# Hybrid SSD / MoE layer: step products and modulation rows rearranged between the front and the decay stage

### Which function is being tuned?

```python
mod = silu(c) @ w_ada + b_ada                      # 6 x 1024 row values
sh1, sc1, g1, sh2, sc2, g2 = split(mod, 6)
h = layer_norm(x) * (1 + sc1) + sh1                # (2048, 1024)
u = h @ w_in                                       # all projections; 32 of its columns are dt_raw
dt = softplus(dt_raw + dt_bias)                    # (2048, 32 heads)
la = dt * -exp(a_log)
a_cum = cumsum(la, inside each chunk of 64)        # used by the scan through exp(...)
# ... scan, short convolution, gates, out projection, second norm with g1, sh2, sc2,
# ... mixture of 32 experts (top 4), last norm with g2
```

### What was edited?

- A new class `Rows` holds the buffers of the modulation products (three for the weights instead of four, and two PSUM banks for the rows instead of three), and lives over `front` and `decay`.
- Group 2 of the modulation (chunks 16 to 23) moves from the token tiles into `decay`: its first three chunks are loaded at the end of `front`, the other five in `decay`, and TensorE makes all eight after it has turned the heads and ahead of the sums. Group 1 goes among tiles 0 to 10.
- The step products of the first three blocks of 512 tokens are made in `front`, behind the transposes of tiles 6, 10 and 14, with a copy by ScalarE; 384 tokens of the fourth block at the end of `front`, and the last 128 tokens at the start of `decay`.
- The split of the step weights into a high and a low part moves from the start of `decay` into `front`.
- The rows get their bias in one VectorE operation on 128 x 512 that reads PSUM, in place of four ScalarE copies and four GpSimd additions of 1 x 512 a group. The two PSUM banks are first filled with zeros by a matmul each.
- The first weight tile of `project` is loaded at the start of `decay`.

```diff
+class Rows:
...
+        self.wa = [sb(f"w{i}", [P, self.W]) for i in range(3)]
...
+        self.psR = [ps(f"row{i}", [P, BANK]) for i in range(2)]
+        self.psH = ps("heads", [P, BANK])
...
+    def load(self, sp, S, A, i):
+        g, k = i // KD, i % KD
+        wait(sp, self.chunk_done, i - len(self.wa) + 1)
+        apart(sp, S)
+        sp.dma_start(self.wa[i % len(self.wa)][:],
+                     A["w_ada"][k * P:(k + 1) * P, g * self.W:(g + 1) * self.W]).then_inc(self.w_in[i % len(self.wa)], 16)
+
+    def chunk(self, pe, S, i):
+        g, k = i // KD, i % KD
+        pe.wait_ge(self.w_in[i % len(self.wa)], 16 * (i // len(self.wa) + 1))
+        for j in range(self.GROUP):
+            last = pe.matmul(self.strip(self.psR[g % 2], j), S.silu_c[:, k:k + 1],
+                             self.wa[i % len(self.wa)][:, j * BANK:(j + 1) * BANK], start=k == 0, stop=k == KD - 1)
+        last.then_inc(self.chunk_done, 1)
+
+    def add(self, dve, g):
+        dve.wait_ge(self.chunk_done, (g + 1) * KD)
+        dve.tensor_tensor(self.bias[g - 1][:], self.psR[g % 2][:], self.bias[g - 1][:], ALU.add).then_inc(self.row_added, 1)
+
+    def store(self, pool, S, g):
+        pool.wait_ge(self.row_added, g)
+        for j in range(self.GROUP):
+            b = (g - 1) * self.GROUP + j
+            apart(pool, S)
+            pool.dma_start(S.ada_d[0:1, b * BANK:(b + 1) * BANK], self.strip(self.bias[g - 1], j)).then_inc(self.row_out, 16)
+        pool.wait_ge(self.row_out, 16 * self.GROUP * g)
...
+def steps_of(pe, S, M, h_hi, h_lo, cols):
+
+    return product(pe, M.psH[0:HEADS, cols.start % BANK:cols.start % BANK + cols.stop - cols.start],
+                   [lambda k, x=x: x[:, k, :] for x in (M.dt_hi, M.dt_lo)],
+                   [lambda k, x=x: x[:, k, cols] for x in (h_hi, h_lo)], KD)
...
@@ front: order of the chunks, sync
-            return [KD + i for i in range(TT) if i * 3 // 4 == t]
+            return [KD + i for i in range(KD) if i * 3 // 2 == t]
...
+                for i in range(2 * KD, 2 * KD + NWA):
+                    load_w(i)
@@ front: tensor
+                pe.wait_ge(consts, 5)
+                for part in M.psR:
+                    pe.matmul(part[:], kept[:, 0:P], kept[:], start=True, stop=True)
...
                 for t in range(TT):
                     turn(t)
                     for i in chunks_with(t):
-                        chunk(i)
+                        M.chunk(pe, S, i)
+                    for b in range(3):
+                        if t == 4 * b + 6:
+                            pe.wait_ge(dt_split, 1)
+                            pe.wait_ge(split, 4 * (b + 1))
+                            wait(pe, M.heads_kept, b)
+                            steps_of(pe, S, M, h_hi, h_lo, slice(b * BANK, (b + 1) * BANK)).then_inc(M.heads_done, 1)
+                pe.wait_ge(split, TT - 1)
+                pe.wait_ge(M.heads_kept, 3)
+                steps_of(pe, S, M, h_hi, h_lo, slice(3 * BANK, SEQ - P))
@@ front: scalar
+                def keep_heads(b):
+                    act.wait_ge(M.heads_done, b + 1)
+                    if b == 2:
+                        act.wait_ge(bgu_out, 32)
+                    act.copy(M.heads[:, b * BANK:(b + 1) * BANK], M.psH[0:HEADS, :]).then_inc(M.heads_kept, 1)
...
+                    if t == 4:
+                        act.wait_ge(S.dt_in, 48)
+                        act.copy(M.dt_hi[:], S.dt_w).then_inc(dt_rounded, 1)
                     if t >= 2:
                         modulate(t - 2)
-                        for g in range(1, NG):
-                            if (g + 1) * KD - 1 in chunks_with(t - 1):
-                                keep_rows(g)
+                    for b in range(3):
+                        if t == 4 * b + 9:
+                            keep_heads(b)
@@ front: vector
+                    if t == 4:
+                        dve.wait_ge(dt_rounded, 1)
+                        dve.tensor_tensor(M.dt_lo[:], S.dt_w, M.dt_hi[:].bitcast(F32), ALU.subtract).then_inc(dt_split, 1)
+                    if t == 14:
+                        dve.wait_ge(bias_in, 16 * GROUP * (NG - 1))
+                        M.add(dve, 1)
@@ decay
+                sp.dma_start(S.prj_w[:], A["w_in_t"][0:P, :].rearrange("p (k m) -> p k m", k=KD)).then_inc(S.prj_in, 16)
+                for i in range(2 * KD + len(M.wa), 3 * KD):
+                    M.load(sp, S, A, i)
...
-                pe.wait_ge(w_split, 1)
-                for b in range(SEQ // BANK):
-                    product(pe, psAT[:, b * BANK:(b + 1) * BANK], [lambda k, x=x: x[:, k, :] for x in (w_hi, w_lo)],
-                            [lambda k, x=x: x[:, k, b * BANK:(b + 1) * BANK] for x in (h_hi, h_lo)], KD).then_inc(heads_done, 1)
+                steps_of(pe, S, M, h_hi, h_lo, slice(SEQ - P, SEQ)).then_inc(heads_done, 1)
                 for t in range(TT):
                     pe.wait_ge(heads_kept, t * P // BANK + 1)
                     last = pe.transpose(psD[:, t * HEADS:(t + 1) * HEADS], acT[:, t * P:(t + 1) * P], S.ident[0:HEADS, 0:HEADS])
                 last.then_inc(dt_done, 1)
+                for i in range(2 * KD, 3 * KD):
+                    M.chunk(pe, S, i)
                 pe.wait_ge(la_ready, 1)
...
                 chain.step(dve.tensor_tensor(v[:], psE[:], S.acum[:], ALU.subtract))
+                M.add(dve, 2)
+
+            @block.gpsimd
+            def _(pool):
+                M.store(pool, S, 2)
@@ project, whole_tiles: sync
-                load_w(sp, 0)
                 sp.dma_start(sums, S.acum_d).then_inc(sums_in, 16)
```

More of the change, by code:

```diff
@@ L167, in product, with __init__, strip @@
     return last
-def front(nc, A, S, sem, sems, h_hi, h_lo):
+class Rows:
+    GROUP = 4
+    W = GROUP * BANK
+    STRIP = P // GROUP
+    def __init__(self, ctx, nc, sem, sems):
+        sb, ps = stack(ctx, nc, "mod")
+        self.wa = [sb(f"w{i}", [P, self.W]) for i in range(3)]
+        self.bias = [sb(f"bias{g}", [P, BANK]) for g in range(2)]
+        self.heads = sb("heads", [HEADS, SEQ])
+        self.dt_hi, self.dt_lo = (sb(f"dt_{n}", [P, KD, HEADS], F32R) for n in ("hi", "lo"))
+        self.psR = [ps(f"row{i}", [P, BANK]) for i in range(2)]
+        self.psH = ps("heads", [P, BANK])
+        self.w_in = sems("mod_w", len(self.wa))
+        self.chunk_done, self.row_added, self.row_out, self.heads_done, self.heads_kept = (
+            sem(f"mod_{n}") for n in ("chunk", "row_added", "row_out", "heads_done", "heads_kept"))
+    def strip(self, t, j):
+        return t[j * self.STRIP:j * self.STRIP + 1, :]
+    def load(self, sp, S, A, i):
[21 more added lines that the diff above has]
+        pool.wait_ge(self.row_out, 16 * self.GROUP * g)
@@ L174, in front @@
+def steps_of(pe, S, M, h_hi, h_lo, cols):
+    return product(pe, M.psH[0:HEADS, cols.start % BANK:cols.start % BANK + cols.stop - cols.start],
+                   [lambda k, x=x: x[:, k, :] for x in (M.dt_hi, M.dt_lo)],
+                   [lambda k, x=x: x[:, k, cols] for x in (h_hi, h_lo)], KD)
+def front(nc, A, S, sem, sems, M, h_hi, h_lo):
     with ExitStack() as ctx:
@@ L179, in front @@
         NG = 6 * D // W
-        NWA = 4
+        NWA = len(M.wa)
         STRIP = P // GROUP
-        assert (NG - 1) * KD == TT and W == 2 * D
+        assert W == 2 * D and NG == 3
         cT = sb("cT", [P, KD])
@@ L190, in front @@
         ht = [sb(f"h{i}", [P, KD, P]) for i in range(2)]
[L191 to L194, removed]
+        kept = sb("kept", [P, BANK])
+        b_up = M.heads[:, FF:2 * FF]
         psT = [ps(f"t{i}", [P, KD, P]) for i in range(2)]
-        psR = [ps(f"row{i}", [P, BANK]) for i in range(NG)]
         psC = ps("cols", [P, BANK // P, GROUP])
[L198 to L201, removed]
+        x_in = sems("nin_x", R)
+        small_in, col_in, consts, silu_done, first_kept, turned, biased, table, bias_in, bias_zero, plus_one, dt_rounded, dt_split = (
+            sem(f"nin_{n}") for n in ("small", "col", "consts", "silu", "first_kept", "turned", "biased", "table", "bias",
+                                      "bias_zero", "plus_one", "dt_rounded", "dt_split"))
         bgu_in, bgu_plus, bgu_out = sem("nin_bgu_in"), sem("nin_bgu_plus"), sem("nin_bgu_out")
@@ L232, in _ @@
                     load_x(t)
-                sp.dma_start(S.dec_w[:], A["w_dt"].rearrange("p (k n) -> p k n", k=KD)).then_inc(S.dec_in, 16)
-                sp.dma_start(S.dec_bias[:], A["dt_bias"][0].partition_broadcast(P)).then_inc(S.dec_in, 16)
-                sp.dma_start(S.dec_alog[:], A["a_log"][0].partition_broadcast(P)).then_inc(S.dec_in, 16)
+                sp.dma_start(S.dt_w, A["w_dt"].rearrange("p (k n) -> p k n", k=KD)).then_inc(S.dt_in, 16)
+                sp.dma_start(S.dt_bias, A["dt_bias"][0].partition_broadcast(P)).then_inc(S.dt_in, 16)
+                sp.dma_start(S.dt_alog, A["a_log"][0].partition_broadcast(P)).then_inc(S.dt_in, 16)
                 for t in range(TT):
@@ L250, in _ @@
```

(83 more changed lines are left out.)

2 lines of the change are left out of this document (removed).

### What did one profiled run look like?

The page is one execution under the profiler, slowest core; times in us unless marked ns, Lnnn a source line. Parts: engine busy times, 40 slices in busy tenths (PEclk is TensorE's granted clock), DMA queues, the critical chain, the costliest instruction groups (busy, mean ns, idle before and its releaser), DMA issues. The chain is left out here.

```text
span 6119.2 us, 78464 instructions
## 1 busy us (share of the span) xinstructions
PE 5785.5 (95%) x27512; PEld 4699.9 (77%) x27512; DVE 4270.6 (70%) x3430; ACT 3157.2 (52%) x2883; POOL 1033.3 (17%) x751
## 2 busy tenths in 40 slices
PE   5899999998999989998959999999999999999995
PEld 2688888886777768886748888888888888888882
DVE  3333300224566565554779999999999999999996
ACT  5222211003444444442337777777777777777772
POOL 1000000002333320001511111111111111111112
PEclk7899999999999999999969999999999999999997
DMA  5311212113444445554329553315468359532455
GB/s 224 119 72 72 79 72 74 46 41 102 132 137 133 136 159 186 183 187 149 128 117 357 170 187 120 120 31 199 150 218 328 123 210 408 212 93 58 139 189 186
DMA packets 298555, 924.56 MB, mean 151 GB/s; under 512 B 25808, under 2 KB 163280, under 8 KB 260368
## 3 DMA queue, kind: packets, MB, share of 16 engines
q1 hardware_dynamic: 207696, 701.59, 31.1%
q0 software_dynamic: 40800, 170.84, 9.9%
q10 hardware_dynamic: 49920, 50.34, 2.4%
HBM read 744.27 MB, written 178.54 MB: 151 GB/s over the span
## 5 line engine op out<-in xcount | busy, mean ns | idle before, releaser
L2012 DVE TENSOR_TENSOR moe_w_lo<-moe_w_gu,moe_w_hi 128x2048 fp32r<-128x2048 f32 x648 | 1441.0, 2287 | 3.0 <-ACT moe_w_hi L1958 3.0
L1958 ACT CAST moe_w_hi<-moe_w_gu 128x2048 fp32r<-128x2048 f32 x648 | 1238.7, 1912 | 378.0 <-PE moe_ps_gu L1901 191.4
L2018 DVE TENSOR_TENSOR moe_w_lo<-moe_w_dn,moe_w_hi 128x2048 fp32r<-128x2048 f32 x324 | 734.2, 2288 | 31.8 <-ACT moe_w_hi L1968 31.8
L1968 ACT CAST moe_w_hi<-moe_w_dn 128x2048 fp32r<-128x2048 f32 x324 | 620.2, 1915 | 256.2 <-PE moe_ps_gu L1901 256.2
L1901 PE MATMUL moe_ps_gu<-moe_w_hi,moe_hT_hi 128*128 128x512 f32 x2592 | 702.6, 393 | 12.3 <-DVE moe_w_lo L2012 12.3
L166 PE MATMUL prj_ps_p<-h_hi,prj_w_hi 128*128 128x512 f32 x1792 | 698.5, 390 | 15.7 <-DVE prj_w_lo L537 15.7
L166 PE MATMUL prj_ps_p<-h_hi,prj_w_lo 128*128 128x512 f32 x1792 | 698.1, 390 | 0.0
L166 PE MATMUL prj_ps_p<-h_lo,prj_w_hi 128*128 128x512 f32 x1792 | 698.1, 390 | 0.0
L1901 PE MATMUL moe_ps_gu<-moe_w_lo,moe_hT_hi 128*128 128x512 f32 x2592 | 694.4, 390 | 0.0
L1901 PE MATMUL moe_ps_gu<-moe_w_hi,moe_hT_lo 128*128 128x512 f32 x2592 | 694.0, 390 | 0.0
L1901 PEld LDWEIGHTS moe_ps_gu<-moe_w_lo,moe_hT_hi 128*128 128x128 f32 x2592 | 487.8, 188 | 101.8
(11 more groups left out here) (322 smaller groups left out, 9553.2 us busy)
## 6 DMA issues: line engine op xcount, KB each, us to landing
moe_w_gu<-in_w_gu_t SPq DMA_DIRECT2D x128, 2048.0 KB, 11.0
moe_w_dn<-in_w_down_t SPq DMA_DIRECT2D x64, 2048.0 KB, 9.6
rows_scratch<-prj_out POOLq DMA_DIRECT2D x48, 1024.0 KB, 4.4
brn_w<-in_w_branch_t SPq DMA_DIRECT2D x64, 768.0 KB, 6.8
prj_w<-in_w_in_t SPq DMA_DIRECT2D x80, 512.0 KB, 4.3
moe_b_gu<-b_gu_scratch SPq DMA_DIRECT2D x32, 1024.0 KB, 8.8
nin_w<-in_w_ada SPq DMA_DIRECT2D x24, 1024.0 KB, 8.0
rows_scratch<-ssd_out ACTq DMA_DIRECT2D x96, 256.0 KB, 2.9
```

What stands on the lines that cost most here:

```text
L1958: act.copy(w_hi[n % NB][:], raw(w_gu, n)).then_inc(gu_hi, 1)
L1968: act.copy(w_hi[(GU + n) % NB][:], raw(w_dn, n)).then_inc(dn_hi, 1)
L2012: dve.tensor_tensor(w_lo[n % NB][:], raw(w_gu, n), w_hi[n % NB][:].bitcast(F32), ALU.subtract).then_inc(gu_lo, 1)
L2018: dve.tensor_tensor(w_lo[b][:], raw(w_dn, n), w_hi[b][:].bitcast(F32), ALU.subtract).then_inc(dn_lo, 1)
```

### How long did it take before?

| what | value |
|---|---|
| median of three runs | 6113.31 us |
| the profiled execution, own time | 6120.77 us |
| its span in the profile | 6119.2 us |
| mean granted TensorE clock, share of full | 0.969 |
| TensorE busy over the span | 5785.5 us (95%) |
| VectorE / ScalarE / GpSimd busy | 4270.6 (70%) / 3157.2 (52%) / 1033.3 us (17%) |
| DMA engines | 924.56 MB, mean 151 GB/s |

### Faster or slower?

About level: a run takes 0.38% less time than it did.

The kernel after takes 6093.91 us (median of five runs, 6089.49 to 6094.64) against 6119.1 us for the kernel before, run beside it. The ratio, taken over all ten runs and not between the two medians, is 0.9962, 95% interval 0.9951 to 0.9972. The profiled execution has a span of 6093.0 us, 26.2 us less than before.

A forecast was written before the change was run, and what follows sets the result against it. The prediction took the first 190 us to be bound by a serial chain of waits, with no engine full. Its terms, -16 - 6 - 10 + 6 + 5 = -21 us, gave 6092 us, range 6078 to 6108.

The forecast's parts named there:

- Fewer weights to load among the token tiles: Front: fewer megabytes loaded ahead of the tiles and modulation rows off ScalarE, expected to give 10 us back.
- some 85: Front: the us that the 16 token tiles were said to take now, against 62 us at 3.9 us apart.
- 38.6 us of TensorE waits: Front: TensorE's waits for modulation weights before the change, cited for the 10 us expected back.
- Three blocks of step products in the front: Front: products ahead of the next tile's transposes, mostly hidden by two PSUM buffers; 2 us lost each, 6 in all.
- VectorE's wait for the heads: Decay stage: of a 26.2 us wait, about 6 and 4 us stay, so 16 us saved.
- Eight weight chunks in the decay stage: Decay stage: chunks put at 17 us against 11.4 us of TensorE idling there, so 5 us lost.
- The early weight load: Projection: first weight tile loaded a stage earlier; of an 11.3 us wait about 5 us stay, 6 us saved.

### Why was the prediction right in its time, and wrong in several of its terms?

The forecast was 6092 us (6078 to 6108), 21 us less than before; measured were 6093.91 us, with 24.4 us won up to the projection's first product. The direction and the path were right: the serial stretch from the end of the last token tile, over the decay stage, to that product (a tile ends with its `h_lo`). Two large terms were each put at about half of what they are, with opposite signs, and that the sum came out close is in part luck.

- **Main cause.** The gain comes mostly from the two moves: the step products out of the decay stage into the front, and the last modulation group out of the front into the decay stage. With both undone and all else kept, the projection's first product came at 181.65 us; with the group moved alone at 172.66 (9.0 us gained), with the products moved alone at 171.77 (9.9 us), with both at 165.58 (16.1 us, less than the 18.9 of the two gains added). The remaining 8.4 us to the kernel before (190.02) are an earlier end of the front (3.6 us, near the scatter), the early weight load (2.7, tested alone), 1.2 us between the last tile and VectorE's first decay step, of which 0.9 stand ahead of the first product, where the step weights were split before (read from timelines, not tested alone), and 0.8 us from the start of the sums to the projection. The whole times agree for the pair: with both undone the ratio to before is 0.9985 (0.9975 to 0.9994), with both made 0.9962 (0.9951 to 0.9972). With either move alone it is 0.9967 (at the widest 0.9954 to 0.9980), and these intervals overlap both others, so what one move alone gives is shown by one timeline each and not by the whole times.
- **Fewer weights to load among the token tiles, forecast to give 10 us: mis-sized.** With the group moved and the products kept out of the front, the last token tile ended at 107.7 us against 127.0 before, 19.3 us earlier. 15.7 of these are the group's (123.4 us with it put back there). The forecast took 3.9 us a tile, 62 us for 16, from "some 85", and then counted 10 of the 23 us without a reason. No row shown gives the 85: from the first tile's activations to the end of the last `h_lo` the trace of before has 93.1 us (33.85 to 126.98). The uncut figure was nearer. The 38.6 us of TensorE waits that it leaned on also hold 11.9 us before 28 us, for the first group, which was not moved.
- **Three blocks of step products in the front, forecast to cost 2 us each because two PSUM buffers hide the rest: mis-sized, 12.5 us.** With the products put back into the decay stage the last tile ended at 107.7 instead of 120.2 us. A block took 5.5 to 7.4 us, less than the 9 allowed for half clock; what was missed is what stands in line with it. Ahead of the first, TensorE waited 5.0 us for a weight chunk, then made the chunk and the block, and ScalarE idled 7.1 us; behind the others it idled 3.7 and 1.2 us, 12.0 in all. Without the products, load waits of 4.5 and 5.0 us cost ScalarE at most 1.1 us each: the buffers had hidden the load wait already, and had little left for the block. The loads nearly stopped meanwhile, too (DMA share 0.17 from 70 to 80 us); what that adds was not taken apart.
- Net, the front was forecast 4 us shorter and became 6.7 us shorter (126.98 to 120.24). The two errors, 9.3 and 6.5 us, largely cancelled.
- **VectorE's wait for the heads (the step products of all heads, turned), forecast to shrink by 16 us: right, and a little larger.** From the last tile to VectorE's first decay step before took 27.6 us and takes 8.4 now, 19.2 us less. Of what stays, the product of 384 tokens outlasts the last tile by 5.6 us (forecast 4), and the last 128 tokens, one copy and the turning take 2.8 (forecast 6).
- **Eight weight chunks in the decay stage, forecast to cost 5 us: slightly under.** The sums start 18.8 us behind VectorE's first step instead of 11.3, 7.5 us later. With this group left out altogether the stretch to the first projection product was 5.1 us shorter.
- **The early weight load, forecast to save 6 us: too much by half.** It saved 2.7 us; with that load alone put back late the stretch from the projection's first operation to its first product grew by 2.8 us. ScalarE's wait ahead of it fell from 11.3 to 8.3 us, and not to the 5 forecast: it now ends with the gate bias, the last of four small loads that stand in the same wait and land 3.7 us after issue, and the meeting of engines ahead of it remains.
- **Not foreseen:** the sums (the running sums of `la`) and their turning took 5.6 us instead of 8.4, since TensorE came to them at the high clock (granted 1.00; before 0.65). Over four kernels with the chunks ahead of them they took 5.6 to 7.5 us, over four without 7.4 to 8.4, so about 1 us of it can be counted on.
- **A reason of mine that fell:** I held for a while that the front was short because ScalarE no longer waits for finished rows (14.4 us of waits and copies before). With ScalarE's copies of one group put back the last tile ended at 116.9 us, no later; with the last group put back among the tiles it ended 11.9 us later. The group is the cause. VectorE's addition of its rows, which moved with it, waited only 0.2 us for TensorE. What in the group it is, the bytes, TensorE's wait for each chunk ahead of the transposes or the chunks' own products, was not taken apart.

As measured, up to the first projection product: front 6.7, heads 19.2, chunks -7.5, sums to the projection 3.3 (2.8 of them the clock), weight load 2.7, in all 24.4 us.

The chip's two clock levels show in these traces: products of 512 columns start 0.43 us apart at the lower level (67.94 to 71.78 us after) and 0.23 us apart at the upper. The Trainium skill, page "TensorE: Matmul & The Clock Gate", Part 1 on the clock gate, says that the default state is throttled and activity releases it, and gives 426.7 and 215.7 ns for starts of back-to-back matmuls of 512 columns. The traces agree in part: behind 11.4 us without a matmul the sums began at the lower level in all four kernels (their first two products took 2.07 to 2.08 us), behind the eight chunks they began at the upper in one of four (1.13 us). Of the two figures the first agrees with the trace; the second is below the 0.23 us here, and the measurement decides.

### What carries over to other kernels?

Work moved from a serial stretch into the gaps of a pipelined one is not free because the engine there is half idle: price it as the engine's longest line of work and waits in order (here load wait, chunk and products, 14 us, of which 7.1 showed as a stall) against the slack of the buffers, which a load wait in the same line may have spent already. Loads moved out of a loop that waits for them may be worth more than counted (here 15.7 us, where 10 were forecast for the whole front); look at what each of two moves gives alone before crediting either. And a preload is worth only what separates it from the next load in the same wait (here 2.7 us of 11.3).

### What did the runs show of the hardware?

The same eight chunks ahead of the same sums left TensorE at the full clock in the kernel after (granted 1.00, 5.6 us) and below it in three others. In two of these TensorE's order in the decay stage was the same: with rows copied by ScalarE in the front (0.82, 6.8 us) and with the projection's first weight tile loaded late (0.79, 7.0 us). In the third all step products stood in the decay stage (0.73, 7.5 us). So a saving from the clock read from one trace is uncertain by about half its size: 1.2 to 1.4 of the 2.8 us were gone in those two.
